# Low part of the light passes' hidden products made by GpSimd instead of VectorE

### What is the reference?

```python
def swiglu(x, w1, w3, w2):
    return (jax.nn.silu(x @ w1) * (x @ w3)) @ w2

def moe_swiglu(x, w_router, w1, w3, w2):
    logits = jnp.einsum('bsd,de->bse', x, w_router).astype(jnp.float32)
    top_v, top_i = lax.top_k(logits, TOP_K)
    top_p = jax.nn.softmax(top_v, axis=-1)
    gates = jnp.sum(jax.nn.one_hot(top_i, N_EXPERTS, dtype=jnp.float32) * top_p[..., None], axis=-2)
    out = jnp.zeros_like(x)
    for e in range(N_EXPERTS):
        out = out + gates[..., e:e + 1].astype(x.dtype) * swiglu(x, w1[e], w3[e], w2[e])
    return out
```

### Which lines change?

GpSimd gets a loop over all passes and chunks. In every chunk of a light pass that is not native, it waits for the high part of the hidden product, subtracts it from the product, writes the low part beside it, and signals TensorE through the same semaphore as VectorE did. VectorE makes this low part only in the heavy pass. Where the work changes hands between the two engines, at the first two chunks of a pass, there are waits that keep the count of the semaphore in order.

```diff
@@ gpsimd program @@
+                def hidden_lo(c, p):
+                    if is_native(p, (W2, c)) or heavy_at(p, c):
+                        return
+                    pool.wait_ge(S["f_hi_ready"], lows(p, c) + 1)
+                    if not (first(p) and c == 0):
+                        pool.wait_ge(S["f_lo_ready"], lows(p, c))
+                    both = hst[c % 2][0].rearrange("p (f s) -> p f s", f=2)
+                    pool.tensor_tensor(both[:, :, LIGHT:2 * LIGHT], hf[c % 2][:, 0:P].rearrange("p (f s) -> p f s", f=2),
+                                       both[:, :, 0:LIGHT].bitcast(F32), ALU.subtract).then_inc(S["f_lo_ready"], 1)
+
+                def body(p, odd):
+                    for c in range(n):
+                        if not (first(p) and c < 2):
+                            hidden_lo(c - 2, p)
+
+                def final(total):
+                    for c in (-2, -1):
+                        hidden_lo(c, total)
+
+                passes(pool, body, lambda: load_total(pool), final)
@@ vector program, hidden @@
                     if heavy_at(p, c):
                         s, h1, h3 = CHUNK, psum[c % 2][:, 0:CHUNK], psum[c % 2][:, CHUNK:2 * CHUNK]
+                        if c in (0, 1):
+                            dve.wait_ge(S["f_lo_ready"], lows(p, c - 1))
@@ vector program, hidden_lo @@
-                    if is_native(p, (W2, c)):
+
+                    if not heavy_at(p, c):
                         return
                     dve.wait_ge(S["f_hi_ready"], lows(p, c) + 1)
-                    a, b = hst[c % 2]
-                    if heavy_at(p, c):
-                        src, dst = psum[2 + c % 2][:, 0:CHUNK], b
-                    else:
-                        src = hf[c % 2][:, 0:P].rearrange("p (f s) -> p f s", f=2)
-                        both = a.rearrange("p (f s) -> p f s", f=2)
-                        a, dst = both[:, :, 0:LIGHT], both[:, :, LIGHT:2 * LIGHT]
-                    dve.tensor_tensor(dst, src, a.bitcast(F32), ALU.subtract).then_inc(S["f_lo_ready"], 1)
+                    if c in (0, 1) and not first(p):
+                        dve.wait_ge(S["f_lo_ready"], lows(p, c))
+                    dve.tensor_tensor(hst[c % 2][1], psum[2 + c % 2][:, 0:CHUNK], hst[c % 2][0].bitcast(F32),
+                                      ALU.subtract).then_inc(S["f_lo_ready"], 1)
```

### What did one profiled run look like?

The page is one execution under the profiler, slowest core; times in us unless marked ns, Lnnn a source line. Parts: engine busy times, 40 slices in busy tenths (PEclk is TensorE's granted clock), DMA queues, the critical chain, the costliest instruction groups (busy, mean ns, idle before and its releaser), DMA issues.

```text
span 1884.8 us, 33464 instructions
## 1 busy us (share of the span) xinstructions
PE 1807.0 (96%) x13336; PEld 1682.3 (89%) x13336; DVE 1528.2 (81%) x1865; ACT 1176.5 (62%) x1413; POOL 44.4 (2%) x37
## 2 busy tenths in 40 slices
PE   7999989989998999999999999999999999999997
PEld 7999989989998999989998889988888888988885
DVE  6986576855556887586869999899999999999996
ACT  5644456434344644456456776687878888887874
POOL 0010100000000010100000000000000000000000
PEclk9999999999999999999999999999999999999999
DMA  7536334465543545434567999899999999999994
GB/s 260 171 124 195 112 119 156 152 240 184 182 149 112 172 143 153 154 115 143 169 268 303 395 392 342 330 401 405 419 418 414 418 412 416 412 419 415 416 416 168
DMA packets 104937, 508.17 MB, mean 270 GB/s; under 512 B 16080, under 2 KB 32720, under 8 KB 57552
## 3 DMA queue, kind: packets, MB, share of 16 engines
q1 hardware_dynamic: 97392, 502.54, 69.5%
q10 hardware_dynamic: 7392, 3.54, 0.7%
HBM read 502.63 MB, written 3.41 MB: 268 GB/s over the span
## 4 chain that ended last, share of the span: by engine, by line
PE 32%; DVE 18%; issue 2%; ACT 1%; DVEq 0%; POOLq 0%; POOL 0%; ACTq 0%
PE banks_all L2166 15%; DVE wm_lo L2510 13%; PE banks_all L2211 6%; PE banks_all L2196 2%; PE banks_all L2181 2%; PE banks_all L2111 1%; PE banks_all L820 1%; PE banks_all L564 1%; PE banks_all L2134 1%; PE banks_all L800 1%; DVE acts L2525 1%; DVE w_lo L1170 1%; DVE acts L2522 1%; DVE work_c L1515 0%; PE banks_all L2122 0%
## 5 line engine op out<-in xcount | busy, mean ns | idle before, releaser
L2510 DVE TENSOR_TENSOR wm_lo<-ring,wm_hi 128x2048 fp32r<-128x2048 f32 x322 | 729.6, 2284 | 5.5 <-ACT wm_hi L2278 5.3
L2278 ACT ACTIVATE wm_hi<-ring 128x2048 fp32r<-128x2048 f32 x322 | 603.8, 1908 | 9.8 <-DMA ring<-moe_units 7.4
L1170 DVE TENSOR_TENSOR w_lo<-raw,w_hi 128x1024 fp32r<-128x1024 f32 x208 | 260.0, 1259 | 116.4 <-ACT w_hi L858 115.8
L2166 PE MATMUL banks_all<-wm_hi,xm 128*128 128x256 f32 x2016 | 286.8, 287 | 3.3 <-DVE xm L2479 3.3
L2166 PEld LDWEIGHTS banks_all<-wm_hi,xm 128*128 128x128 f32 x2016 | 264.0, 192 | 22.5 <-issue 12.4
L858 ACT ACTIVATE w_hi<-raw 128x1024 fp32r<-128x1024 f32 x208 | 217.7, 1052 | 101.5 <-PE banks_all L564 42.4
L2166 PE MATMUL banks_all<-wm_lo,xm 128*128 128x256 f32 x1792 | 256.5, 286 | 15.9 <-DVE wm_lo L2510 15.9
L2166 PEld LDWEIGHTS banks_all<-wm_lo,xm 128*128 128x128 f32 x1792 | 231.4, 192 | 23.5 <-DVE wm_lo L2510 22.6
L564 PE MATMUL banks_all<-x_hi,w_hi 128*128 128x256 f32 x1088 | 160.6, 291 | 0.1
L564 PE MATMUL banks_all<-x_lo,w_hi 128*128 128x256 f32 x1088 | 154.3, 285 | 1.3 <-DVE x_lo L434 1.3
L564 PE MATMUL banks_all<-x_hi,w_lo 128*128 128x256 f32 x1088 | 153.4, 284 | 0.0
(11 more groups left out here) (380 smaller groups left out, 2338.0 us busy)
## 6 DMA issues: line engine op xcount, KB each, us to landing
ring<-moe_units SPq DMA_DIRECT2D x336, 1024.0 KB, 8.0
raw<-mix_units SPq DMA_DIRECT2D x208, 512.0 KB, 3.6
work_c<-dense_units SPq DMA_DIRECT2D x16, 1024.0 KB, 4.8
raw<-dense_units SPq DMA_DIRECT2D x12, 1024.0 KB, 4.8
dcv<-dense_units SPq DMA_DIRECT2D x5, 1024.0 KB, 4.7
h<-x SPq DMA_DIRECT2D x2, 512.0 KB, 4.1
gates<-cdiag SPq DMA_DIRECT2D x2, 512.0 KB, 8.2
flat_u<-work_e ACTq DMA_DIRECT2D x2, 512.0 KB
```

What stands on the lines that cost most here:

```text
L1170: o.run(dve.tensor_tensor(w_lo[pair_of(u)][cut], raw[u % MIX_SLOTS][cut], w_hi[pair_of(u)][cut].bitcast(F32), ALU.subtract), S["unit_lo"])
L2166: last = pe.matmul(out, x_of(p, odd)[a][:, k, :], w[b][:, k, :], start=(j == 0 and k == 0), stop=(j == len(products) - 1 and k == KD - 1))
L2278: act.activation(pair_at(p, place)[0], slot_at(place), ACT.Copy).then_inc(S["unit_hi"], 1)
L2510: dve.tensor_tensor(b, slot_at(place), a.bitcast(F32), ALU.subtract).then_inc(S["unit_lo"], 1)
```

### What were the times without the change?

| | busy us | share of the span | instructions |
|---|---|---|---|
| TensorE matmul (PE) | 1807.0 | 96% | 13336 |
| TensorE weight load (PEld) | 1682.3 | 89% | 13336 |
| VectorE (DVE) | 1528.2 | 81% | 1865 |
| ScalarE (ACT) | 1176.5 | 62% | 1413 |
| GpSimd (POOL) | 44.4 | 2% | 37 |

### What was predicted before the run?

VectorE, TensorE and DMA were taken to bound the light passes almost equally. Of 12 us on the path DMA leaves 7, less about 2.5 for slowed operations and later signals: 4.5 us gain, 1882.0 us, 8 in 10 between 1873 and 1890.

### Faster or slower?

Change in run time: +0.19%.

The kernel after takes 1889.73 us (median of 20 runs, 1887.03 to 1891.84) against 1886.24 us before (median of 20, 1883.08 to 1888.46): a ratio of 1.0019, 95% interval 1.0012 to 1.0025. It is slower by 0.19%, some 3.5 us, and the interval lies wholly above 1, so the loss is small but real.

What follows compares the result with a forecast made beforehand.

Steps and rivals of the forecast that it cites:

- VectorE, TensorE and DMA are within a few per cent, and VectorE leads for about half of each pass: Light passes: VectorE busy 95.8 of 100 us, TensorE 98.4, DMA always; VectorE paces a chunk in 7.33 us, TensorE in 6.57.
- Taking the operation off VectorE is worth 12 us on the path, of which DMA leaves 7: Light passes: 7 passes x 6 x 0.284 = 12 us on the path; DMA can give back only 7 us.
- The first term: Light chunks that VectorE paces: the removed 0.284 us operation, six times in each of 7 passes, 12 us on the path.
- The other term: DMA limit: five full light passes gain some 0.8 us each, 4 us; first and last up to 1.7 each, 3 us.
- Some 2.5 us go to VectorE operations slowed by GpSimd and to the later signal: Deduction of about 2.5 us from the 7 us, for slower VectorE operations beside GpSimd and a slower engine's later signal.
- the forecast's own 7 us: Gain that DMA allows over all light passes, 4 us plus 3 us, before the deduction of about 2.5 us.
- The later signal of the slower engine costs something: GpSimd's later signal, a part of the deduction of about 2.5 us, with no size of its own.
- The strongest way to be slower: GpSimd well over 1 us, or VectorE stretched beyond 0.284 us; 0.15 us net loss in 84 chunks, half on path: 1893 us.

### Why the forecast went the wrong way

The main cause: the work taken off VectorE comes back as waiting on VectorE. While VectorE runs an operation with two inputs in SBUF, the GpSimd subtraction that was released does not get on (2.03 us in the median, 0.459 at its shortest), and when that VectorE operation ends, GpSimd goes first and the next operation of VectorE takes 2546 ns instead of 2284. In a chunk that VectorE paces, the removed operation gives back 0.20 us and the hold costs 0.26 us: 7.33 us became 7.39, and a light pass takes 106.88 us where it took 106.52. At 0.06 us in some 42 chunks that is 2.5 of the 3.5 us. The remaining 1 us fits a second, smaller cost at the end of the stage: there nothing hides the later signal of the slower engine, TensorE waited 2.3 us for GpSimd's low part, and its last products were done some 2 us later than VectorE's last operation would have allowed. With the subtraction of GpSimd added beside an otherwise unchanged kernel the chunk took 7.59 us and the kernel 9.3 us more (ratio 1.0049, 1.0032 to 1.0066); with a GpSimd operation that writes as much and reads nothing, the time was that of before (0.9998). The GpSimd operation also ended 0.31 to 0.32 us behind the VectorE operation that it met in 83 of 84 cases, and of the 84, only the three that no VectorE operation with two SBUF inputs followed stretched nothing.

By the Trainium skill (SBUF — State Buffer, "SBUF: two separate sides") VectorE and GpSimd share a pair of ports under an exclusive lock, and a VectorE operation with two SBUF inputs contends with a GpSimd operation that reads SBUF; whichever comes second is fully blocked. The traces agree in who meets whom, down to the memset that held nobody up. They show a shorter hold than the operation itself: 0.26 us on VectorE for an operation that takes 0.459 us at its shortest.

The measured time, 1889.73 us, lies just inside the stated range of 1873 to 1890 us, but on the other side of before than the 1882.0 us that were forecast. Point by point:

- "VectorE, TensorE and DMA are within a few per cent, and VectorE leads for about half of each pass": right. In the unchanged kernel VectorE paced a chunk in 7.33 us in one part of a pass and TensorE in 6.57 in the other, and within a pass what the change did to the time shows in the first part alone (7.39 against 7.33, and 6.58 against 6.57).
- "Taking the operation off VectorE is worth 12 us on the path, of which DMA leaves 7": right in size, in part by luck, for two errors pulled against each other. With the low part made by nobody the kernel took 1877.98 us against 1887.78, by the ratio 9.1 us less (5.7 to 12.6). The first term was read too large: the removed operation was counted with its duration of 0.284 us, but its successor starts 0.20 us behind it in the timeline, and the chunk shrank by just that, from 7.33 to 7.13 us. Six chunks in seven passes at 0.20 us give 8.4 us. The other term, what DMA can give back, was put too small. It was 0.8 us for each full light pass, worked out from a pass of 105.9 us at 416 GB/s. In the traces such a pass took 106.52 us before and 105.47 with the low part made by nobody: 1.05 us less, of the 1.2 us that six chunks at 0.20 us give. DMA does begin to bound: in that run ScalarE waited 25.2 us for the ring between 1260 and 1760 us, where it had waited 5.4, while the transfers rose from 416 to 418 GB/s.
- "Some 2.5 us go to VectorE operations slowed by GpSimd and to the later signal": this step failed. It was an estimate without a row, no run shows 2.5 us for it, and it was a fifth to a quarter of the true cost. The slowed operations cost some 0.25 us in every chunk, 84 x 0.25 = 21 us of VectorE's time. What the whole term came to at the end is 9.1 + 3.5 = 12.6 us by the gain forgone and the loss measured (the late signal at the end of the stage included), and 9.3 us (6.0 to 12.5) by the run with the GpSimd subtraction added alone. Taken off the forecast's own 7 us, even the smaller of the two, 9.3, leaves a loss: that term alone turned the sign.
- "The later signal of the slower engine costs something": right, but only at the end. A chunk that TensorE paces took 6.58 us against 6.57, and up to the last two chunks TensorE never waited for GpSimd. There it waited once, 2.3 us, on the chain that ended last, which cost some 2 us (at a granted clock of 0.66 for a part of it, so the share of the wait itself is not known). With GpSimd making only an eighth of the columns, at a clock of 1.00, the same place cost some 1 us.
- "The strongest way to be slower: GpSimd takes well over 1 us beside a busy VectorE, or stretches VectorE's operations by more than they were relieved of": this is the mechanism that came, but the price given, 0.15 us net in each of 84 chunks, was too high. The net loss was 0.06 us in a chunk that VectorE paces; 42 such chunks make 2.5 us, and with 1 to 2 us at the end of the stage 3.5 to 4.5, against a measured 2.3 to 4.7. The bound was set at the 0.284 us taken off, and 0.26 us were enough, since the removed operation had freed only 0.20.

What would be left of the change with a shorter GpSimd operation was measured too: with GpSimd making an eighth of the columns the chunk took 7.15 us and the kernel 1882.57 us (ratio 0.9969), two thirds of the whole gain. Of the missing 3.2 us some 0.8 are the hold (42 chunks at 0.02 us) and some 1 the wait at the end; the remainder is within the spread (0.9954 to 0.9985). An order of work in which the GpSimd operation would fall beside operations of VectorE that read PSUM was not tried. The kernel after has a single full case of it, at 1107.85 us: GpSimd took 0.459 us, and the product with one PSUM input that VectorE ran beside it took the 0.422 us that its neighbour took too.

### What carries over to other kernels?

Before elementwise work is moved from VectorE to GpSimd, look at what VectorE runs at that time: if these are operations with two SBUF inputs, put down for each GpSimd operation that reads SBUF a wait on VectorE, and compare it with what VectorE is relieved of; for a 128x128 fp32 subtraction these were 0.26 us against 0.20. Price a removed operation by the distance from its start to the start of the next, not by its duration. Look also at the last piece of a stage, where no other work hides the slower engine's signal: here it cost another 1 to 2 us, once. And look for the cost in the operations that were not touched: their median stayed at 2284 ns, and only the longest and the mean told of it.

### What did the runs show of the hardware?

- A GpSimd subtraction (128x2x64 fp32, both inputs in SBUF) took 0.459 us at its shortest, with VectorE idle or reading one input from PSUM, and 2.03 us in the median beside back-to-back VectorE subtractions with two SBUF inputs. It ended 0.31 to 0.32 us behind the VectorE operation that it met (83 of 84), and made the next VectorE operation with two SBUF inputs 0.26 us longer, whether that was one of 2284 ns (2546) or of 284 ns (about 550).
- A GpSimd memset of the same 128x128 fp32 tile took 0.205 us inside such VectorE operations and stretched none of them (at most 2295 ns). A GpSimd subtraction of 128x16 elements, 0.218 us at its shortest, took 1.72 us in the median in the same place.
- The hold on VectorE went nearly with the size of the GpSimd operation: with 128x16 elements in place of 128x128 the mean of the stretch's weight operations was 2290 ns, against 2362 with the whole and 2284 with no GpSimd operation beside them.
